# Branch A's K and V projection moved out of the projection phase and issued between the batches of the stick-breaking phase

## The chip, the cores and the metric

The kernel runs as one program on the 8 cores of a Trainium2 chip. Each core handles one of the two batch elements (cores 0 to 3 the first, 4 to 7 the second) and owns every fourth block of 128 query rows of it, 16 blocks in all. No core waits for another inside the program. The metric is the time in microseconds (us) of the slowest core.

## What is computed

`reference.py` is one decoder block on sequences of 8192 tokens plus a leading block of 128 (padding and 16 meta tokens), model width 1024. The part that matters here:

```python
xn = _rmsnorm(x, norm_w)
proj = jnp.einsum('bld,dp->blp', xn, w_in)
qa, ka, va, za, qbq, kbk, vbv, zb, gates = jnp.split(proj, SPLIT_POINTS, axis=-1)
oa = _merge_heads(_stick_breaking(_heads(qa, 8), _heads(ka, 8), _heads(va, 8)))
...
# _stick_breaking, for each query block against all earlier keys:
log_1m = jnp.where(visible, jax.nn.log_sigmoid(-z), 0.0)
later = lax.cumsum(log_1m, axis=3, reverse=True) - log_1m
w = jnp.where(visible, jnp.exp(jax.nn.log_sigmoid(z) + later), 0.0)
```

The stick-breaking attention (branch A) needs K and V (`ka`, `va`) of all 65 blocks of 128 tokens, while queries are needed only for the blocks that a core owns. Branch B is a sliding-window attention; both are gated, projected and added to the input.

## The kernel before

The program has four phases, `phase1`, `phase_sb`, `phase_swa` and `phase4`. In each, Python code emits operations into a list (`S.op`), with the tiles that each reads and writes. `Sched.run` then writes every engine's operations in exactly the order in which they were emitted, and puts a wait in front of an operation whose inputs come from another engine. An engine's queue is thus in program order, and an operation that waits holds up all that stands behind it on its engine. A phase starts when all of the phase before is done.

**Phase 1** first computes K and V of branch A for all 8320 tokens, in 17 chunks of 512 tokens (the last has 128). For a chunk, `prep_chunk` loads the transposed input (`xs`, 2 MB), ScalarE squares it, TensorE sums the squares over channels with a matrix of ones (`psr`), ScalarE makes the inverse root out of it (`Ln`, then `Exp`, line 205 and 207), and VectorE scales the input to `xw` (line 296, 8 instructions). Then TensorE projects K (4 groups of 8 matmuls, copied out of PSUM by VectorE, line 325) and V (4 groups, copied by ScalarE, line 339), in two PSUM banks that alternate; results go to DRAM (`kt_d`, `v_d`). The next chunk is prepared while this one is projected. After that the same phase prepares the own 2048 tokens (`hTo`, 4 chunks) and computes queries, gates and branch B's inputs.

**The stick-breaking phase** (`phase_sb`) goes over two halves of the heads (`hf`), 8 pairs of query blocks (`ip`), and for each pair over key blocks from the last visible one down to 0, one step for each key block. Up to NB = 4 steps form a batch; there are 160. The key blocks that a pair needs grow with it: pair 0 needs blocks 0 to 8, pair 1 blocks 0 to 16, pair 7 all. For batch `bi` the loop emits, in this order:

- for each step of it: TensorE's running sums over keys in PSUM (`e_cum`, tile `b_B`, line 576), VectorE's additions of them to the logits (`e_arg`, line 584), and, for a step of batch `bi + 2`, the logits (`e_zA`, line 547) and their copy out of PSUM (`e_zs`, line 561);
- the product with V of the batch before (`e_AV(bi - 1)`, tile `b_O`, line 604), then, with `e_load(bi + 4)`, SyncE's loads of K and V (`b_KTr`, line 528, and `b_Vr`, line 530) of a later batch into the slot that has become free;
- on ScalarE `e_E(bi + 1)` and `e_Lp(bi + 1)` (exponential and logarithm of the next batch, lines 566 and 570), and `e_W(bi)` (line 589), which needs the last addition of batch `bi`.

The sliding-window phase and `phase4` follow; the change does not touch them.

## Time and profile before

| what | us |
|---|---|
| runs: median of 2 (lowest, highest) | 2912.03 (2882.77, 2941.29) |
| the profiled execution, its own time | 2877.9 |
| span of its slowest core (core 6) | 2876.3 |
| spans of all cores | 2869.0 to 2876.3 |
| busy in that span: TensorE, VectorE, ScalarE, GpSimd | 1896.8, 1844.6, 1851.6, 171.1 |

An engine's busy time counts its instructions alone, not its waits. The stages have different limits, so that the shares over the whole span say little; the tables by stretches of time are the ones to read.

### The profile page before, as it was taken

To read this page: it belongs to the slowest core of one execution; us is meant where nothing else is said; L and a number is where in the kernel's file an instruction comes from. 1 tells how busy PE (TensorE), PEld (TensorE's weight loads), DVE (VectorE), ACT (ScalarE), POOL (GpSimd) and SP (SyncE) were. 2 spreads that over 40 slices of the span, in tenths; PEclk is the share of its full clock that TensorE was granted. 3 is DMA by queue.
4 is the path that set the end of the run, shared out by engine and by line. 5 is a ranking of instruction groups with operands and counts; after the bars stand their busy time and mean duration, and the time that the engine had idled before them with its cause. 6 is when DMAs were issued, how large, how long until landed. Compare 5 with 4: busy or idle time off the path is not lost. (4 is left out here: it accounts for less than half of the span.)

```text
span 2876.3 us, 44540 instructions; the slowest of 8 cores (2869.0 to 2876.3 us)
## 1 busy us (share of the span) xinstructions
PE 1896.8 (66%) x15183; PEld 971.6 (34%) x15408; DVE 1844.6 (64%) x2433; ACT 1851.6 (64%) x915; POOL 171.1 (6%) x213
## 2 busy tenths in 40 slices
PE   3999577985536676666666676666666666525178
PEld 1444233432313333333333333333333333214133
DVE  2454432014258888888888878888888888645344
ACT  2444323333239889898989988889989989714100
POOL 0111000000100000000000000000000000000063
PEclk9999788996779999999999999999999999955589
DMA  5655523452031111111111111111111111030593
GB/s 160 211 182 196 157 88 103 151 186 73 30 113 50 51 50 46 54 39 54 45 55 46 39 52 49 51 57 41 54 40 54 42 59 45 19 106 1 176 303 135
DMA packets 234235, 249.32 MB, mean 87 GB/s; under 512 B 16576, under 2 KB 192704, under 8 KB 233376
## 3 DMA queue, kind: packets, MB, share of 16 engines
q1 hardware_dynamic: 219568, 199.00, 23.0%
q0 software_dynamic: 12336, 39.07, 3.5%
q10 hardware_dynamic: 2112, 8.39, 0.7%
q8 instruction: 130, 2.13, 0.3%
q14 instruction: 89, 0.73, 0.1%
HBM read 196.88 MB, written 49.55 MB: 86 GB/s over the span
## 5 line engine op out<-in xcount | busy, mean ns | idle before, releaser
L576 PE MATMUL b_B<-b_Lp,b_cb 128*128 128x512 bf16 x2084 | 667.6, 386 | 547.1 <-DVE b_zs L584 509.8
L584 DVE TENSOR_TENSOR b_zs<-b_B,b_zs 128x512 f32<-128x512 f32 x1120 | 770.4, 688 | 207.9 <-PE b_O L604 126.9
L561 DVE COPY b_zs<-b_zA 128x1024 f32<-128x1024 f32 (+1 forms) x592 | 684.0, 1160 | 87.1 <-ACT b_W L589 52.5
L589 ACT ACTIVATE b_W<-b_zs 128x4096 bf16<-128x4096 f32 (+2 forms) x160 | 509.6, 3186 | 140.9 <-DVE b_zs L584 140.9
L570 ACT ACTIVATE b_Lp<-b_E 128x4096 bf16<-128x4096 f32 (+2 forms) x160 | 510.5, 3190 | 15.2 <-ACT b_E L566 0.7
L566 ACT ACTIVATE b_E<-b_zs 128x4096 f32<-128x4096 f32 (+2 forms) x160 | 508.1, 3176 | 7.6 <-DVE b_zs L561 7.6
L576 PEld LDWEIGHTS b_B<-b_Lp,b_cb 128*128 128x128 bf16 x2240 | 153.7, 96 | 875.9 <-issue 862.0
L547 PE MATMUL b_zA<-b_QT,b_KTr 128*128 128x128 bf16 x4480 | 363.7, 220 | 51.7 <-DMA b_KTr<-kt_d 39.1
L547 PEld LDWEIGHTS b_zA<-b_QT,b_KTr 128*128 128x128 bf16 x4480 | 306.5, 98 | 202.9 <-issue 68.3
L141 PE MATMUL ps<-xwo,wt 128*128 128x512 bf16 x1004 | 236.5, 395 | 11.8 <-DVE wt L276 7.7
L296 DVE SCALAR_TENSOR_TENSOR xw<-xs,nwt,R 128x512 bf16<-128x512 f32 (+1 forms) x168 | 110.0, 727 | 89.4 <-ACT R L207 89.4
L604 PE MATMUL b_O<-b_W,b_Vr 128*64 128x128 bf16 x4480 | 158.9, 223 | 0.2
L141 PEld LDWEIGHTS ps<-xwo,wt 128*128 128x128 bf16 x1024 | 103.0, 101 | 136.5 <-issue 26.0
L141 PE MATMUL ps<-xw,Wk 128*128 128x512 bf16 (+1 forms) x595 | 138.9, 389 | 14.4 <-DVE xw L296 12.8
L604 PEld LDWEIGHTS b_O<-b_W,b_Vr 128*64 128x64 bf16 x4480 | 133.4, 111 | 40.2 <-issue 40.2
L402 ACT ACTIVATE fo<-ps 128x512 bf16<-128x512 f32 x96 | 57.1, 597 | 105.0 <-PE ps L141 100.4
L618 POOL DMA_DIRECT2D oa_d<-b_oo x32 | 22.7, 712 | 1698.5 <-DVE b_oo L613 1617.8
L141 PE MATMUL ps<-Wv,xw 128*128 128x512 bf16 x508 | 114.0, 379 | 0.5
L141 PE MATMUL psr<-sq,cb 128*128 128x512 bf16 (+1 forms) x197 | 60.4, 460 | 81.4 <-ACT sq L287 81.0
L276 DVE CAST wt<-wst 128x1024 bf16<-128x1024 f32 x32 | 22.0, 692 | 135.7 <-PE ps L141 129.5
L368 ACT ACTIVATE sq<-u 128x512 bf16<-128x512 f32 x32 | 20.1, 629 | 137.3 <-DVE u L366 137.3
L325 DVE CAST kto<-ps 128x512 bf16<-128x512 f32 (+1 forms) x68 | 45.5, 668 | 93.6 <-PE ps L141 91.5
(75 smaller groups left out, 1373.0 us busy)
## 6 DMA issues: line engine op xcount, KB each, us to landing
b_KTr<-kt_d SPq DMA_DIRECT2D x144, 256.0 KB, 3.1
b_Vr<-v_d SPq DMA_DIRECT2D x144, 256.0 KB, 2.9
xs<-hT SPq DMA_DIRECT2D x16, 2048.0 KB, 14.5
wst<-w_in SPq DMA_DIRECT2D x33, 512.0 KB, 4.3
kt_d<-kto POOLq DMA_DIRECT2D x64, 128.0 KB, 6.8
v_d<-vo POOLq DMA_DIRECT2D x16, 512.0 KB, 10.6
xs<-hTo SPq DMA_DIRECT2D x4, 2048.0 KB, 11.5
g_d<-fo POOLq DMA_DIRECT2D x16, 512.0 KB, 5.2
```

The costliest lines, as they stand in the source:

```text
L141: ins = pe.matmul(out, lhsT=l, rhs=r, start=(first and i == 0), stop=(last and i == n - 1))
L296: ins = e.scalar_tensor_tensor(out=xwv[:, kc, :], in0=xsv[:, kc, :], scalar=nwt[:, kc:kc + 1], in1=R[:, b, 0:Tn], op0=ALU.mult, op1=ALU.mult)
L325: S.op("dve", lambda e, pb=pb, pp=pp, Tn=Tn, b=b: e.tensor_copy(out=kto[:, b, pp * 512:pp * 512 + Tn], in_=ps[:, pb, 0:Tn]), reads=[("ps", ...
L402: S.op("act", lambda e, pb=pb, dst=dst, fn_=fn_: e.activation(out=dst, in_=ps[:, pb, :], func=fn_), reads=[("ps", pb)], writes=[dkey])
L547: ins = e.matmul(zA[:, zb, c * 512 + hl * 128:c * 512 + (hl + 1) * 128], lhsT=KTr[:, slot, pp * NB * 128 + jb * 128:pp * NB * 128 + (jb + ...
L561: S.op("dve", lambda e: e.tensor_copy(out=zs[:, bi % 3, j * 1024 + lo:j * 1024 + hi], in_=zA[:, si % 2, lo:hi]), reads=[("zA", si % 2)], w ...
L566: S.op("act", lambda e: e.activation(out=bview(E, 0, bi), in_=bview(zs, bi % 3, bi), func=AF.Exp), reads=[("zs", bi % 3, j) for j in range ...
L570: S.op("act", lambda e: e.activation(out=bview(Lp, bi % 2, bi), in_=bview(E, 0, bi), func=AF.Ln, bias=1.0, scale=1.0), reads=["E"], writes ...
L576: S.op("pe", lambda e: e.matmul(B[:, c * 512:(c + 1) * 512], lhsT=lhs, rhs=Lp[:, bi % 2, j * 1024 + c * 512:j * 1024 + (c + 1) * 512], sta ...
L584: S.op("dve", lambda e: e.tensor_tensor(out=zv, in0=B[:, c * 512:(c + 1) * 512], in1=zv, op=ALU.add), reads=[("B", c), ("zs", bi % 3, j)], ...
L589: S.op("act", lambda e: e.activation(out=bview(W, bi % 2, bi), in_=bview(zs, bi % 3, bi), func=AF.Exp), reads=[("zs", bi % 3, j) for j in ...
L604: ins = e.matmul(O[rh * 64:(rh + 1) * 64, c * 256 + pp * 128:c * 256 + (pp + 1) * 128], lhsT=Vr[:, slot, jb * 256 + hl * 64:jb * 256 + (hl ...
```

## The change

The chunk loop for K and V leaves phase 1, with the loading of its weights. `phase_sb` gets tiles of its own for the same work in chunks of CT = 256 tokens (33, the last with 128 tokens), with one PSUM bank (`aps`, printed as `a_ps`), and two input buffers (`axs`), through which the weights are loaded first. The squares are now computed by GpSimd; both K and V are copied out of PSUM by VectorE. A Python generator `gen_A` emits a chunk in 8 pieces: the preparation (load, squares, sum of squares, inverse root, scaling), four K groups, two V groups, and the store of V. `pump(3)` at the end of every batch emits three pieces. `need_blocks`, in front of a batch's load of K and V, emits as many pieces as are still missing for its key blocks, all at once. The loads now also depend on the stores of the chunks that they read. NB falls from 4 to 3, which makes 214 batches out of the 592 steps.

```diff
-            load_w(Wk[:], "Wk", C_KA, 512, 0, 512)
-            load_w(Wv[:], "Wv", C_VA, 512, 0, 512)
             Wkv = Wk[:].rearrange("p (kc c) -> p kc c", kc=8)
-            Wvv = Wv[:].rearrange("p (kc c) -> p kc c", kc=8)
...
-            def chunk_geom(ci):
...
-            xwvs = {0: prep_chunk(T.hT, 0, 512, 0)}
-            for ci in range(17):
...
-                for pp in range(4):
-                    pb = next_ps()
...
-                if ci + 1 < 17:
-                    t1, Tn1 = chunk_geom(ci + 1)
-                    xwvs[ci + 1] = prep_chunk(T.hT, t1, Tn1, (ci + 1) % 2)
-                for bl in range(nb):
-                    pb = next_ps()
-                    S.op("pe", lambda e, pb=pb, bl=bl, xwv=xwv: _mm_group(
-                        e, ps[:, pb, :], [(xwv[:, kc, bl * 128:(bl + 1) * 128], Wvv[:, kc, :]) for kc in range(8)]),
-                        reads=["Wv", ("xw", b)], writes=[("ps", pb)])
-                    S.op("act", lambda e, pb=pb, bl=bl, b=b: e.activation(
-                        out=vo[:, b, bl * 512:(bl + 1) * 512], in_=ps[:, pb, :], func=AF.Copy),
-                        reads=[("ps", pb)], writes=[("vo", b)])
-                blk0 = t0 // 128
-                S.op("pool", lambda e, b=b, nb=nb, blk0=blk0: e.dma_start(
-                    out=T.v_d[:, blk0 * 512:(blk0 + nb) * 512], in_=vo[:, b, 0:nb * 512]),
-                    reads=[("vo", b)], writes=[("v_d", ci)], dma_key=("vo", b))
...
-        NB = 4
+        NB = 3
         NR = 5
+        CT = 256
...
+        aps = pt("a_ps", [128, 512], F32)
+        axs = sb("a_xs", [128, 2, 8 * CT], F32)
...
+        for wi, (wdst, wkey, wc0) in enumerate(((aWkv, "aWk", C_KA), (aWvv, "aWv", C_VA))):
+            for hc in range(2):
+                b = (wi * 2 + hc) % 2
+                c0 = wc0 + hc * 256
+                stg = axs[:, b, :].rearrange("p (kc c) -> p kc c", kc=8)
+                S.op("sync", lambda e, stg=stg, c0=c0: e.dma_start(
+                    out=stg, in_=T.w_in.rearrange("(kc p) c -> p kc c", p=128)[:, :, c0:c0 + 256]),
+                    writes=[("axs", b)], dma_key=("axs", b))
+                S.op("dve", lambda e, stg=stg, wdst=wdst, hc=hc: e.tensor_copy(out=wdst[:, :, hc * 256:(hc + 1) * 256], in_=stg),
+                     reads=[("axs", b)], writes=[wkey])
...
+        def gen_A():
+            for ci in range(NCH):
...
+                src = T.hT.rearrange("(kc p) t -> p kc t", p=128)[:, :, t0:t0 + Tn]
+                S.op("sync", lambda e, xsv=xsv, src=src: e.dma_start(out=xsv, in_=src), writes=[("axs", b)], dma_key=("axs", b))
+                S.op("pool", lambda e, b=b, Tn=Tn: e.tensor_tensor(out=asq[:, b, 0:8 * Tn], in0=axs[:, b, 0:8 * Tn],
+                                                                   in1=axs[:, b, 0:8 * Tn], op=ALU.mult),
+                     reads=[("axs", b)], writes=[("asq", b)])
+                S.op("pe", lambda e, sqv=sqv, Tn=Tn: _mm_group(e, aps[:, 0:Tn], [(ones, sqv[:, kc, :]) for kc in range(8)]),
+                     reads=[("asq", b), "cb"], writes=["aps"])
+                S.op("act", lambda e, Tn=Tn: e.activation(out=aRl[:, 0:Tn], in_=aps[:, 0:Tn], func=AF.Ln, bias=aeps[:, 0:1], scale=1.0 / D),
+                     reads=["aps", "aeps"], writes=["aRl"])
+                S.op("act", lambda e, Tn=Tn, b=b: e.activation(out=aR[:, b, 0:Tn], in_=aRl[:, 0:Tn], func=AF.Exp, scale=-0.5),
+                     reads=["aRl"], writes=[("aR", b)])
+
+                def f_xw(e, xsv=xsv, xwv=xwv, b=b, Tn=Tn):
+                    ins = None
+                    for kc in range(8):
+                        ins = e.scalar_tensor_tensor(out=xwv[:, kc, :], in0=xsv[:, kc, :], scalar=anw[:, kc:kc + 1], in1=aR[:, b, 0:Tn],
+                                                     op0=ALU.mult, op1=ALU.mult)
+                    return ins
+                S.op("dve", f_xw, reads=[("axs", b), "anw", ("aR", b)], writes=[("axw", b)])
+                yield
+                for pp in range(4):
+                    S.op("pe", lambda e, pp=pp, xwv=xwv, Tn=Tn: _mm_group(
+                        e, aps[:, 0:Tn], [(aWkv[:, kc, pp * 128:(pp + 1) * 128], xwv[:, kc, :]) for kc in range(8)]),
+                        reads=["aWk", ("axw", b)], writes=["aps"])
+                    S.op("dve", lambda e, pp=pp, Tn=Tn, b=b: e.tensor_copy(out=akto[:, b, pp * CT:pp * CT + Tn], in_=aps[:, 0:Tn]),
+                         reads=["aps"], writes=[("akto", b)])
+                    yield
+                S.op("pool", lambda e, Tn=Tn, b=b, t0=t0: e.dma_start(
+                    out=T.kt_d[:, :, t0:t0 + Tn].rearrange("g p t -> p g t"),
+                    in_=akto[:, b, :].rearrange("p (g t) -> p g t", g=4)[:, :, 0:Tn]),
+                    reads=[("akto", b)], writes=[("kt_d", ci)], dma_key=("akto", b))
+                for bl in range(nbk):
+                    S.op("pe", lambda e, bl=bl, xwv=xwv: _mm_group(
+                        e, aps[:, :], [(xwv[:, kc, bl * 128:(bl + 1) * 128], aWvv[:, kc, :]) for kc in range(8)]),
+                        reads=["aWv", ("axw", b)], writes=["aps"])
+                    S.op("dve", lambda e, bl=bl, b=b: e.tensor_copy(out=avo[:, b, bl * 512:(bl + 1) * 512], in_=aps[:, :]),
+                         reads=["aps"], writes=[("avo", b)])
+                    yield
+                blk0 = t0 // 128
+                S.op("pool", lambda e, b=b, nbk=nbk, blk0=blk0: e.dma_start(
+                    out=T.v_d[:, blk0 * 512:(blk0 + nbk) * 512], in_=avo[:, b, 0:nbk * 512]),
+                    reads=[("avo", b)], writes=[("v_d", ci)], dma_key=("avo", b))
+                a_state["done"] = ci + 1
+                yield
+        bgA = gen_A()
+
+        def pump(nq):
+            for _ in range(nq):
+                if next(bgA, "end") == "end":
+                    return
+
+        def need_blocks(kb_hi):
+            while a_state["done"] * CT < (kb_hi + 1) * 128 and a_state["done"] < NCH:
+                pump(1)
...
@@ -523,12 +581,14 @@
             kb_lo, kb_hi = steps[bt[-1]]["kb"], steps[bt[0]]["kb"]
             nj = kb_hi - kb_lo + 1
             slot = bi % NR
+            need_blocks(kb_hi)
+            dkeys = [(nm, ci) for nm in ("kt_d", "v_d") for ci in range(kb_lo * 128 // CT, (kb_hi * 128 + 127) // CT + 1)]
             ksrc = T.kt_d[2 * hf:2 * hf + 2, :, kb_lo * 128:(kb_hi + 1) * 128].rearrange("g p t -> p g t")
             kdst = KTr[:, slot, :].rearrange("p (g t) -> p g t", g=2)[:, :, 0:nj * 128]
-            S.op("sync", lambda e: e.dma_start(out=kdst, in_=ksrc), writes=[("KTr", slot)], dma_key=("KTr", slot))
+            S.op("sync", lambda e: e.dma_start(out=kdst, in_=ksrc), reads=dkeys, writes=[("KTr", slot)], dma_key=("KTr", slot))
             vdst = Vr[:, slot, 0:nj * 256].rearrange("p (j c) -> p j c", c=256)
             S.op("sync", lambda e: e.dma_start(out=vdst, in_=vsrc[:, kb_lo:kb_hi + 1, hf * 256:(hf + 1) * 256]),
-                 writes=[("Vr", slot)], dma_key=("Vr", slot))
+                 reads=dkeys, writes=[("Vr", slot)], dma_key=("Vr", slot))
...
                 e_E(bi + 1)
                 e_Lp(bi + 1)
             e_W(bi)
+            pump(3)
         for si in batches[nbt - 1]:
             e_AV(si)
+        pump(10 ** 6)
```

TensorE in the stick-breaking phase, around the end of a full batch. `b_B` are the running sums, `b_zA` the logits, `b_O` the product with V. Before:

```order
L547 MATMUL b_zA<-b_QT,b_KTr 128x128 x8
L576 MATMUL b_B<-b_Lp,b_cb 128x512 x2
L604 MATMUL b_O<-b_W,b_Vr 64x128 x32
L576 MATMUL b_B<-b_Lp,b_cb 128x512 x2
L547 MATMUL b_zA<-b_QT,b_KTr 128x128 x8
L576 MATMUL b_B<-b_Lp,b_cb 128x512 x4
```

and now, where `a_ps` is the projection's one PSUM bank (`a_sq` the squares, `a_Wk` a K group, `a_Wv` a V group):

```order
L607 MATMUL b_zA<-b_QT,b_KTr 128x128 x8
L636 MATMUL b_B<-b_Lp,b_cb 128x512 x2
L664 MATMUL b_O<-b_W,b_Vr 64x128 x24
L141 MATMUL a_ps<-a_Wv,a_xw 128x512 x8
L141 MATMUL a_ps<-a_sq,b_cb 128x256 x8
L636 MATMUL b_B<-b_Lp,b_cb 128x512 x2
L607 MATMUL b_zA<-b_QT,b_KTr 128x128 x8
L636 MATMUL b_B<-b_Lp,b_cb 128x512 x4
```

Between a batch's product with V and the next batch's first sums there now stand one V group and the next chunk's sum of squares (other batches have other pieces there).

SyncE's queue in the same phase, with what each load waits for (`s_pe` is TensorE's semaphore, `dq` those of transfers). Before:

```order
L528 DMA b_KTr<-kt_d 128x2x512 [waits dq55]
L530 DMA b_Vr<-v_d 128x4x256 [waits dq54,s_pe]
L528 DMA b_KTr<-kt_d 128x2x512 [waits dq53]
L530 DMA b_Vr<-v_d 128x4x256 [waits dq52,s_pe]
L528 DMA b_KTr<-kt_d 128x2x512 [waits dq51]
L530 DMA b_Vr<-v_d 128x4x256 [waits dq50,s_pe]
```

and now:

```order
L588 DMA b_KTr<-kt_d 128x2x384 [waits dq54]
L590 DMA b_Vr<-v_d 128x3x256 [waits dq53,s_pe]
L588 DMA b_KTr<-kt_d 128x2x384 [waits dq52]
L590 DMA b_Vr<-v_d 128x3x256 [waits dq51,s_pe]
L588 DMA b_KTr<-kt_d 128x2x384 [waits dq50]
L590 DMA b_Vr<-v_d 128x3x256 [waits dq49,s_pe]
L493 DMA a_xs<-hT 128x8x256 [waits dq63,s_pool,s_dve]
```

A chunk's load of its input (`a_xs`) stands behind a load of V that waits for TensorE.

## Rows read from the trace of the kernel before

**Rows 1.** Stretches: from:to, length, busy us (count) per engine, granted clock, DMA share, GB/s.

```profile
0.00:312.00 312.00, 258.27 (x1176) 115.46 (x1200) 139.00 (x210) 118.91 (x118) 45.72 (x88) 1.00 0.59 188
312.00:360.50 48.50, 14.05 (x32) 4.17 (x33) 22.30 (x34) 19.56 (x13) 0.54 (x1) 0.55 0.41 135
360.50:788.00 427.50, 322.88 (x1443) 148.26 (x1472) 109.05 (x180) 142.60 (x207) 30.11 (x56) 0.86 0.32 106
788.00:825.50 37.50, 0.00 (x0) 0.00 (x0) 13.71 (x1) 0.00 (x0) 0.00 (x0) 0.50 0.50 145
825.50:2507.00 1681.50, 1120.88 (x11263) 601.03 (x11424) 1396.37 (x1728) 1511.86 (x481) 21.24 (x30) 0.98 0.16 48
```

**Rows 2.** Timeline, first 60 us: start, length, engine, line, operation, count [idle before].

```profile
23.99 1.23 DVE L276 CAST Wv<-wst 128x2048 bf16<-128x2048 f32 x1 [2.16 <-DMA wst<-w_in]
...
34.68 3.62 ACT L287 ACTIVATE sq<-xs 128x4096 bf16<-128x4096 f32 x1
...
38.44 3.57 PE L141 MATMUL psr<-sq,cb 128*128 128x512 bf16 x8 [38.44 <-ACT sq L287]
...
43.63 5.39 DVE L296 SCALAR_TENSOR_TENSOR xw<-xs,nwt,R 128x512 bf16<-128x512 f32 x8 [18.41 <-ACT R L207]
...
49.16 9.60 PE L141 MATMUL ps<-xw,Wk 128*128 128x512 bf16 x32 [7.15 <-DVE xw L296]
...
58.60 1.89 PE L141 MATMUL psr<-sq,cb 128*128 128x512 bf16 x8
```

**Rows 3.** Timeline from 300 us, where the chunk loop ends.

```profile
301.10 2.19 DVE L296 SCALAR_TENSOR_TENSOR xw<-xs,nwt,R 128x128 bf16<-128x128 f32 x8 [0.62 <-ACT R L207]
...
311.95 3.61 ACT L287 ACTIVATE sq<-xs 128x4096 bf16<-128x4096 f32 x1
...
360.51 31.68 PE L141 MATMUL ps<-xwo,wt 128*128 128x512 bf16 x133 [7.75 <-DVE wt L276]
```

**Rows 4.** Timeline of VectorE, one full batch of the stick-breaking phase.

```profile
1353.08 1.48 DVE L584 TENSOR_TENSOR b_zs<-b_B,b_zs 128x512 f32<-128x512 f32 x2
1354.47 1.22 DVE L561 COPY b_zs<-b_zA 128x1024 f32<-128x1024 f32 x1
1356.52 1.49 DVE L584 TENSOR_TENSOR b_zs<-b_B,b_zs 128x512 f32<-128x512 f32 x2 [0.83 <-PE b_O L604]
...
1364.62 1.48 DVE L584 TENSOR_TENSOR b_zs<-b_B,b_zs 128x512 f32<-128x512 f32 x2
```

**Rows 5.** Waits of SyncE's queue, 860 to 2400 us: us in total, times, longest.

```profile
SPq L102 <- PE b_O L604: 1362.8, 146, 11.2
```

**Rows 6.** Groups of VectorE and ScalarE by shape: busy us, mean ns | idle before.

```profile
L325 DVE CAST kto<-ps 128x512 bf16<-128x512 f32 x64 | 44.3, 692 | 88.0 <-PE ps L141 85.9 <-remote 2.1
...
L325 DVE CAST kto<-ps 128x128 bf16<-128x128 f32 x4 | 1.2, 292 | 5.6 <-PE ps L141 5.6
...
L763 ACT ACTIVATE w_dn<-w_dn 128x256 f32<-128x256 f32 x32 | 13.3, 417 | 2.9
```

**Rows 7.** Groups of GpSimd by shape, the same columns.

```profile
L854 POOL TENSOR_TENSOR f_mg<-f_m 128x512 bf16<-128x512 f32 x32 | 40.5, 1265 | 48.6 <-DVE f_m L852 48.6
...
L842 POOL TENSOR_TENSOR f_br<-f_oab,f_zab 128x4096 bf16<-128x4096 bf16 x4 | 31.7, 7924 | 224.6 <-DMA f_zab<-zbs_d 224.6
```

**Rows 8.** DMA issues: count, KB each, median us from issue to landing.

```profile
v_d<-vo POOLq DMA_DIRECT2D x16, 512.0 KB, 10.6
xs<-hTo SPq DMA_DIRECT2D x4, 2048.0 KB, 11.5
...
wst<-w_in SPq DMA_DIRECT2D x4, 1024.0 KB, 8.5
f_wst<-w_br SPq DMA_DIRECT2D x4, 1024.0 KB, 5.6
...
xs<-hT SPq DMA_DIRECT2D x1, 512.0 KB, 4.1
```

**Rows 9.** Timeline from 812 us, where the stick-breaking phase's first loads are issued.

```profile
817.49 0.59 SPq L528 DMA_DIRECT2D b_KTr<-kt_d  x1
...
825.56 0.58 PE L547 MATMUL b_zA<-b_QT,b_KTr 128*128 128x128 bf16 x4 [39.12 <-DMA b_KTr<-kt_d]
```

More of the change, by code:

```diff
@@ L470, in phase_sb @@
         O = pt("b_O", [128, 512], F32)
+        aps = pt("a_ps", [128, 512], F32)
+        axs = sb("a_xs", [128, 2, 8 * CT], F32)
+        axw = sb("a_xw", [128, 2, 8 * CT], BF16)
+        asq = sb("a_sq", [128, 2, 8 * CT], BF16)
+        aRl = sb("a_Rl", [128, CT], F32)
+        aR = sb("a_R", [128, 2, CT], F32)
+        aWk = sb("a_Wk", [128, 8 * 512], BF16)
+        aWv = sb("a_Wv", [128, 8 * 512], BF16)
+        akto = sb("a_kto", [128, 2, 4 * CT], BF16)
+        avo = sb("a_vo", [128, 2, 2 * 512], BF16)
+        anw = sb("a_nw", [128, 8], F32)
+        aeps = sb("a_eps", [128, 1], F32)
+        ones = cb[:, 384:512]
         ident = cb[:, 0:128]
@@ L487, in phase_sb @@
                     qkeys.append(("QT", qi))
+        S.op("sync", lambda e: e.dma_start(out=anw[:], in_=T.nw[:, :]), writes=["anw"], dma_key="anw")
+        S.op("dve", lambda e: e.memset(aeps[:], EPS), writes=["aeps"])
+        aWkv = aWk[:].rearrange("p (kc c) -> p kc c", kc=8)
+        aWvv = aWv[:].rearrange("p (kc c) -> p kc c", kc=8)
+        for wi, (wdst, wkey, wc0) in enumerate(((aWkv, "aWk", C_KA), (aWvv, "aWv", C_VA))):
[8 more added lines that the diff above has]
+                     reads=[("axs", b)], writes=[wkey])
@@ new lines, in phase_sb @@
+        NCH = (LP + CT - 1) // CT
+        a_state = {"done": 0}
+        def gen_A():
+            for ci in range(NCH):
+                t0 = ci * CT
+                Tn = min(CT, LP - t0)
+                nbk = Tn // 128
+                b = ci % 2
+                xsv = axs[:, b, 0:8 * Tn].rearrange("p (kc t) -> p kc t", kc=8)
+                xwv = axw[:, b, 0:8 * Tn].rearrange("p (kc t) -> p kc t", kc=8)
+                sqv = asq[:, b, 0:8 * Tn].rearrange("p (kc t) -> p kc t", kc=8)
+                src = T.hT.rearrange("(kc p) t -> p kc t", p=128)[:, :, t0:t0 + Tn]
[41 more added lines that the diff above has]
+                yield
```

14 lines of the change are left out of this document (removed).

## The prediction

> **What bounds the kernel now.** I read the stretches first. The chunk loop for K and V takes the first 312 us, with TensorE busy 258 of them at full clock; it is bound by matmuls and its other engines hide behind them. The stick-breaking phase takes 1681.5 us, more than half of the span, with ScalarE busy 1512, VectorE 1396 and TensorE 1121 [rows 1]. A full batch of four steps returns after 1364.62 − 1353.08 = 11.54 us. VectorE works through it almost without a gap: a pair of additions and a copy of logits take 2.53 us, four of them 10.1. Its largest gap, 0.83 us, is where the next batch's first addition waits until TensorE is past the product with V (`b_O`) [rows 4]. So the period is a ring: VectorE's additions, then TensorE's product with V and first sums, then additions again. Whatever is put on VectorE or TensorE between two batches lengthens this ring by its own length, unless it falls into that gap. ScalarE's idle tenth can't be used by work that TensorE and VectorE have to do in the same place.
>
> SyncE matters too: 146 times its queue waited for `b_O` [rows 5]. That is the load of V that must not overwrite its slot. What stands behind it in that queue cannot start before the product with V of that very batch is done.
>
> **Removed from phase 1.** The preparation of the own tokens is what follows the chunk loop; its first square starts at 311.95 now [rows 3]. Afterwards its loads are first in line. A 2 MB load takes 11.5 us [rows 8] and two start together, so the first square comes between 15 us and the 34.68 of today's first chunk, which had four weight loads ahead of it [rows 2]; I take 22. Saved: 312 − 22 = **290** (277 to 297). What follows is the same work in the same order.
>
> **Added ahead of the first batch.** Batches 0 to 4 are loaded before the first logits, and batch 4 belongs to pair 1, which needs blocks 0 to 16. So 9 of the 33 chunks are emitted before any stick-breaking work, and TensorE takes them in that order. Now the first logits follow 8 us after the first loads (817.49, 825.56) [rows 9]. Then:
> - Start: the weights take what they take today, until 23.99 + 1.23 = 25.2 us with an issue at about 2.5, so 23; the first chunk's load and squares end some 10 later: 33.
> - A chunk is a chain through one PSUM bank. Sum of squares (8 matmuls of 256 columns, half of 1.89 plus a drain, 1.0) [rows 2], two ScalarE operations on 128x256 (0.42 each, together 0.9) [rows 6], scaling: 8 instructions between 2.19 for 128 columns [rows 3] and 5.39 for 512 [rows 2], in proportion 3.3; hand-offs of 0.14 each (49.16 against 43.63 + 5.39), some 0.4. That is 5.6.
> - A K group: matmuls 1.0 at full clock, 1.9 at half, copy 0.42 (between 0.29 and 0.69 [rows 6]), two hand-offs 0.25: 1.7 or 2.6. A V group: 1.89 or 3.57, copy 0.69, hand-offs 0.25: 2.8 or 4.5.
> - Clock: after 7.15 us without work TensorE started 32 matmuls that took 9.60 us, and after idling 8 took 3.57; the same 8 in a dense stretch took 1.89 [rows 2]. These are the 1.2 and 2.4 GHz levels. In a chunk the wait for scaling is 4.6 us, so I take two K groups at half clock, and V between its two prices: 8.6 + 6.4.
> - Sum 20.6 a chunk, 185 for nine. The loads of batches 0 to 3 stand in SyncE's queue after chunk 4 and wait until its V is stored (5, half of the 10.6 for twice the bytes), their issue takes some 6, then chunk 5's load and squares (11) begin: 23.
>
> 33 + 185 + 23 − 8 = **+233** (205 to 275).
>
> **Added between batches.** Chunks 9 to 32 (23.5 full ones) come three pieces at a time behind `b_O` of a batch, at some 60 batches. Their K and V groups have the prices above; nothing of the next batch can pass them. The preparation is the dear piece, since its load is emitted in the same place: SyncE issues it behind the load of V, hence after `b_O` (0.6); 1 MB lands in 5.6 to 8.5 us, the line between 512 KB (4.1) and 2 MB (11.5) gives 6.6, I take 6.8 [rows 8]; GpSimd squares 128x2048: by the 4096-column product 3.96, by four of the 512-column sums in float 5.06, I take 4.5 [rows 7]; the sum of squares, at half clock after such a wait, 1.9; ScalarE 0.9; scaling 3.3; five hand-offs 0.6. Together 18.6, in which TensorE and VectorE wait for a chain that runs through five queues. ScalarE has `e_W` of that batch to do, and nothing else, since the next exponential stands behind the inverse root in its queue.
>
> In 3 of 8 batches there is a preparation. Of twelve K groups three then follow it at half clock: 7.7 a chunk; V at full clock: 5.7. The next batch's sums also start at half clock: 2. To deduct: the last piece of a batch covers part of the gap (0.5 × 8/3 = 1.3), and in one case of three a V group runs beside the load (1.0). 18.6 + 7.7 + 5.7 + 2 − 2.3 = 31.7 a chunk, × 23.5 = 745; chunks 9 and 12 come where SyncE runs ahead, −14. **+731**. With the cheap ends (5.6, 4.0, full clock) a chunk is 27, which gives 620; with 8.5, 5.1 and half clock 42, which gives 970.
>
> **NB 3.** 54 more batches. If each keeps the 11.54 − 10.12 = 1.4 us of its boundary, +77. But three steps need a shorter product with V, and the 0.4 us that a copy waits for `e_W` may go: −0.08 a step on 528 full steps, −42, against 16 extra short batches at 2 us: −10. I take **+20**. The stores' new dependencies cost nothing beyond what is counted: a store lands within 11 us, and a batch is loaded four batches ahead.
>
> **Sum**, against the profiled execution's own 2877.9 us (0.2% under the faster run, 1.2% under the median of the two): 2878 − 290 + 233 + 731 + 20 = **3572**, 24% slower.
>
> **Rivals.**
> *The load hides.* If SyncE came to a chunk's load a batch earlier, load and squares would run beside the batch, and TensorE would stay at full clock: 23.5 × (10.9 + 3.9) − 14 = 334 less, 3240; without the gain in clock 3330. For it: SyncE has little to do, and the input buffer is free long before. Against it: the order, in which the load stands behind a V load that waits, and 146 such waits. Forecast of this case 3290.
>
> *Half clock throughout.* With TensorE waiting this much it may never stay at 2.4 GHz between the chunks: K 10.3, V 9.0, and 4 for the batches' own sums, a chunk 39.6; 25 for each of the first nine. 2878 − 290 + 273 + 917 + 20 = 3798. For it: where the own tokens are prepared, TensorE works 14 of 48.5 us and the granted clock is 0.55; in the stretch after, with 323 of 427, it is 0.86 [rows 1]. Against it: five of eight batches have no preparation, and the phase at two thirds busy has 0.98. The Trainium skill, TensorE: Matmul & The Clock Gate, section Loop structure matters more than you think, says that copies out of PSUM don't cost the matmuls their warmth, while a wait for a transfer ahead of each does. By that rule the K and V groups of batches without a preparation stay at full clock; no row here has them in this place.
>
> *Faster: the pieces fill gaps.* The mechanism would be that VectorE and TensorE do the pieces in time in which they idle anyway, 285 and 560 us of this phase [rows 1], and that the chunks ahead of the first batch keep today's pace (17.3 us for 512 columns, 8.7 for 256: 78). 2878 − 290 + 33 + 78 − 8 + 20 = 2711, 6% faster. VectorE's part of a chunk is 3.3 + 4 × 0.42 + 2 × 0.69 = 6.4 us, 150 in all, which would fit. It decides at 7 us a chunk: each us that a chunk adds to the ring costs 23.5, so that 2711 reaches today's time there; and with the first nine at 233, even free chunks give 2841. Against it: VectorE's idle time lies in gaps under a microsecond [rows 4], and a single preparation asks for 18. The Trainium skill, Perfetto Trace Analysis, section Optimization Strategy, holds that interleaving stages with different limits can help; what it would do here is this rival, and the trace does not bear it out.
>
> **How the numbers follow.** Sum as forecast 0.70 (3400 to 3750), half clock throughout 0.16 (3798), load hidden 0.09 (3290), gaps filled 0.03, near no change 0.02. Eight in ten lie between 3380 and 3810: the lower end takes the cheap chunk of 27 with 205 ahead (about 3410) and some of the hidden load, the upper one most of the half-clock case. 2% is about what a measurement of this kernel can tell from no change: faster 0.03, same 0.02, slower 0.95.
>
> **What would show it.** The first own square near 22 us; 9 chunks ahead of the first logits, some 240 us; then, in the first 60 of 214 batches, `b_O` followed by an `a_xs` load, a GpSimd square of 4 to 5 us, and a VectorE gap of 13 to 15 us in each of 24 places; a stick-breaking stretch after them like today's, 2.8 to 3.0 us a step. If SyncE's `a_xs` issues come well before `b_O` ends, or VectorE's gaps stay under 5 us, I am wrong, and the time is 3300 or less; if the granted clock between the chunks is near 0.5, it is near 3800.

## The result, and the profile after

The changed kernel takes 3473.45 us (median of 11 runs, 3465.66 to 3500.98) against 2881.88 of the kernel before on the same chip (10 runs): ratio 1.206, 95% interval 1.2032 to 1.2089. The profiled execution took 3471.2 us; its slowest core is core 1, with a span of 3469.7. In some runs the cores of one die have a lower granted clock and take longer: such runs are left out of all ratios and of the median of e9, where they are half, and the stages of e2, e4, e5 and e7, which ran once, are read from a core that is free of it.

Stretches of core 1: from:to, length, busy us (count) of TensorE, its weight loads, VectorE, ScalarE and GpSimd, granted clock, DMA share, GB/s.

```profile
0.00:50.00 50.00, 10.34 (x24) 3.06 (x24) 11.98 (x20) 16.39 (x11) 0.20 (x4) 0.86 0.63 181
...
551.00:795.70 244.70, 109.78 (x505) 55.82 (x506) 56.36 (x125) 9.29 (x19) 40.40 (x26) 0.70 0.17 53
795.70:1886.00 1090.30, 582.88 (x4348) 316.23 (x4347) 516.18 (x797) 429.94 (x226) 124.55 (x83) 0.79 0.18 55
1886.00:2277.60 391.60, 276.53 (x2769) 145.86 (x2767) 334.16 (x415) 367.02 (x149) 2.87 (x4) 0.99 0.16 48
2277.60:3099.50 821.90, 580.95 (x5645) 304.28 (x5645) 687.23 (x854) 761.48 (x316) 11.57 (x17) 0.97 0.17 48
```

Set against the stretches of before [rows 1]: the 312 us of the chunk loop are gone. 244.7 us now pass between the first sum of squares and the first logits, with TensorE busy less than half of them. While chunks are interleaved, up to 1886, VectorE works 47% of the time and ScalarE 39%, where they had 83% and 90%. After that the phase runs as it did: the second half of the heads takes 821.9 us.

The square of the own tokens answers to the one at 311.95 of before [rows 3]:

```profile
15.40 3.62 ACT L287 ACTIVATE sq<-xs 128x4096 bf16<-128x4096 f32 x1
```

One chunk ahead of the first logits, in the timeline: start, length, engine, line, operation [idle before, what ended it].

```profile
720.17 0.54 POOL L531 DMA_DIRECT2D v_d<-a_vo  x1 [4.86 <-DVE a_vo L527]
720.73 3.61 POOL L494 TENSOR_TENSOR a_sq<-a_xs 128x2048 bf16<-128x2048 f32 x1
724.48 1.86 PE L141 MATMUL a_ps<-a_sq,b_cb 128*128 128x256 bf16 x8 [5.65 <-POOL a_sq L494]
...
730.93 1.86 PE L141 MATMUL a_ps<-a_xw,a_Wk 128*128 128x256 bf16 x8 [4.58 <-DVE a_xw L507]
...
738.25 1.03 PE L141 MATMUL a_ps<-a_xw,a_Wk 128*128 128x256 bf16 x8 [0.68 <-DVE a_kto L516]
...
746.02 0.54 POOL L531 DMA_DIRECT2D v_d<-a_vo  x1 [4.86 <-DVE a_vo L527]
746.58 3.61 POOL L494 TENSOR_TENSOR a_sq<-a_xs 128x2048 bf16<-128x2048 f32 x1
750.33 1.86 PE L141 MATMUL a_ps<-a_sq,b_cb 128*128 128x256 bf16 x8 [5.65 <-POOL a_sq L494]
```

The squares start 0.56 us after GpSimd begins to issue the store of V of the chunk before, not when their input has landed. TensorE thus waits 5.65 us for them, and again 4.58 for the scaling; the sum of squares and the first K groups run at half clock (1.86 us against 1.03). A chunk takes 750.33 − 724.48 = 25.9 us.

One preparation between two batches:

```profile
1227.28 0.53 PE L664 MATMUL b_O<-b_W,b_Vr 128*64 128x128 bf16 x12
1227.90 0.36 SPq L590 DMA_DIRECT2D b_Vr<-v_d  x1
1228.46 0.37 SPq L493 DMA_DIRECT2D a_xs<-hT  x1
...
1234.37 3.59 POOL L494 TENSOR_TENSOR a_sq<-a_xs 128x2048 bf16<-128x2048 f32 x1 [8.40 <-DMA a_xs<-hT]
1238.11 1.87 PE L141 MATMUL a_ps<-a_sq,b_cb 128*128 128x256 bf16 x8 [10.30 <-POOL a_sq L494]
1240.08 0.47 ACT L499 ACTIVATE a_Rl<-a_ps,a_eps 128x256 f32<-128x256 f32 x1 [13.89 <-PE a_ps L141]
...
1241.51 3.26 DVE L507 SCALAR_TENSOR_TENSOR a_xw<-a_xs,a_nw,a_R 128x256 bf16<-128x256 f32 x8 [12.61 <-ACT a_R L501]
...
1244.92 1.86 PE L141 MATMUL a_ps<-a_xw,a_Wk 128*128 128x256 bf16 x8 [4.94 <-DVE a_xw L507]
...
1246.58 1.06 PE L636 MATMUL b_B<-b_Lp,b_cb 128*128 128x512 bf16 x2
1246.88 0.42 DVE L516 CAST a_kto<-a_ps 128x256 bf16<-128x256 f32 x1 [2.12 <-PE a_ps L141]
```

The load of the input is issued 0.65 us after the last product with V, behind the load of V that waited for it. From there to the end of the scaling 17.0 us pass (1227.81 to 1244.77); TensorE idles 10.30 + 4.94 of them, VectorE 12.61, ScalarE 13.89. The page sums such waits up (busy, mean ns | idle before):

```profile
L507 DVE SCALAR_TENSOR_TENSOR a_xw<-a_xs,a_nw,a_R 128x256 bf16<-128x256 f32 (+1 forms) x264 | 106.4, 475 | 390.9 <-ACT a_R L501 390.9
...
L141 PE MATMUL a_ps<-a_sq,b_cb 128*128 128x256 bf16 (+1 forms) x264 | 60.3, 407 | 360.7 <-POOL a_sq L494 360.7
```

### The profile page after: what moved, and what is told of

Same layout as the page of the kernel before. It is cut to its first block and busy times, and to the rows that moved or that the text cites. A ratio compares the mean times of both kernels' runs of the same rounds, so it can differ in the third digit from the quotient of the medians.

```text
span 3469.7 us, 47378 instructions; the slowest of 8 cores (3453.6 to 3469.7 us)
## 1 busy us (share of the span) xinstructions
PE 2066.6 (60%) x16048; PEld 1077.2 (31%) x16048; DVE 1907.8 (55%) x2691; ACT 1789.9 (52%) x1027; POOL 287.0 (8%) x227
## 5 line engine op out<-in xcount | busy, mean ns | idle before, releaser
L636 PE MATMUL b_B<-b_Lp,b_cb 128*128 128x512 bf16 x2240 | 734.2, 397 | 479.7 <-DVE b_zs L644 444.8
L649 ACT ACTIVATE b_W<-b_zs 128x3072 bf16<-128x3072 f32 (+2 forms) x214 | 521.0, 2434 | 401.7 <-DVE b_zs L644 399.9
L630 ACT ACTIVATE b_Lp<-b_E 128x3072 bf16<-128x3072 f32 (+2 forms) x214 | 521.4, 2436 | 19.9 <-ACT b_E L626 0.4
L626 ACT ACTIVATE b_E<-b_zs 128x3072 f32<-128x3072 f32 (+2 forms) x214 | 518.0, 2420 | 26.3 <-DVE b_zs L621 26.2
L507 DVE SCALAR_TENSOR_TENSOR a_xw<-a_xs,a_nw,a_R 128x256 bf16<-128x256 f32 (+1 forms) x264 | 106.4, 475 | 390.9 <-ACT a_R L501 390.9
L141 PE MATMUL a_ps<-a_xw,a_Wk 128*128 128x256 bf16 (+1 forms) x1056 | 182.2, 331 | 171.4 <-DVE a_xw L507 114.9
L141 PE MATMUL a_ps<-a_sq,b_cb 128*128 128x256 bf16 (+1 forms) x264 | 60.3, 407 | 360.7 <-POOL a_sq L494 360.7
L141 PEld LDWEIGHTS a_ps<-a_xw,a_Wk 128*128 128x128 bf16 x1056 | 110.9, 115 | 239.1 <-issue 209.3
L141 PE MATMUL a_ps<-a_Wv,a_xw 128*128 128x512 bf16 x520 | 124.5, 382 | 41.1 <-DVE a_vo L527 23.6
L494 POOL TENSOR_TENSOR a_sq<-a_xs 128x2048 bf16<-128x2048 f32 (+1 forms) x33 | 117.0, 3546 | 270.2 <-DMA a_xs<-hT 259.7
```

The source lines that it names most:

```text
L141: ins = pe.matmul(out, lhsT=l, rhs=r, start=(first and i == 0), stop=(last and i == n - 1))
L494: S.op("pool", lambda e, b=b, Tn=Tn: e.tensor_tensor(out=asq[:, b, 0:8 * Tn], in0=axs[:, b, 0:8 * Tn], in1=axs[:, b, 0:8 * Tn], op=ALU.mul ...
L507: ins = e.scalar_tensor_tensor(out=xwv[:, kc, :], in0=xsv[:, kc, :], scalar=anw[:, kc:kc + 1], in1=aR[:, b, 0:Tn], op0=ALU.mult, op1=ALU.mult)
L626: S.op("act", lambda e: e.activation(out=bview(E, 0, bi), in_=bview(zs, bi % 3, bi), func=AF.Exp), reads=[("zs", bi % 3, j) for j in range ...
L630: S.op("act", lambda e: e.activation(out=bview(Lp, bi % 2, bi), in_=bview(E, 0, bi), func=AF.Ln, bias=1.0, scale=1.0), reads=["E"], writes ...
L636: S.op("pe", lambda e: e.matmul(B[:, c * 512:(c + 1) * 512], lhsT=lhs, rhs=Lp[:, bi % 2, j * 1024 + c * 512:j * 1024 + (c + 1) * 512], sta ...
```

## The experiments

The stages of all kernels. "First half" is the stretch from the first logits to the last output store of the first half of the heads, in which all interleaved chunks fall; "a chunk" is what it takes more than 845.9 us (NB = 3 without chunks, e3), over the chunks of 256 tokens interleaved in it: 23.5, in e8 and e9 12.5.

| kernel | time, us | first logits | first half | a chunk |
|---|---|---|---|---|
| before (NB 4) | 2881.88 | 825.6 | 856.8 | |
| after | 3473.45 | 795.7 | 1482.0 | 27.1 |
| e1 load and squares a chunk earlier | 3203.07 | 754.2 | 1259.2 | 17.6 |
| e2 all chunks ahead | 3465.71 | 1389.3 | 844.4 | |
| e3 before with NB 3 | 2867.38 | 827.7 | 845.9 | |
| e4 matmuls to hold the clock | 3505.25 | 805.7 | 1479.4 | 27.0 |
| e5 the same, in both waits | 3508.55 | 792.4 | 1484.1 | 27.2 |
| e6 preparation taken apart | 3049.94 | 728.0 | 1129.6 | 12.1 |
| e7 squares on ScalarE | 3427.01 | 758.2 | 1428.8 | 24.8 |
| e8, e10 matmuls in TensorE's waits | 2791.13 | 738.6 | 855.2 | 0.7 |
| e9 those matmuls at the batch's end | 2880.94 | 738.9 | 945.3 | 8.0 |

The theory: a piece costs every wait that it meets in the place where it is emitted, since each engine takes its queue in order, and there the load's place behind a waiting load of V is the dear part. The first rival: TensorE's half clock is what costs.

**e1, load and squares of the next chunk emitted a chunk earlier.**

```diff
-                S.op("sync", ... dma_start(out=xsv, in_=src) ...)      # load of chunk ci
-                S.op("pool", ... tensor_tensor(out=asq[:, b, ...]) ...)  # its squares
+                if ci == 0:
+                    load_sq(0)
+                if ci + 1 < NCH:
+                    load_sq(ci + 1)
```

> The changed kernel, but a chunk's load and squares are emitted one chunk earlier, ahead of the preparation of the chunk before. Theory (the time is a chain through in-order queues, and its dear part is the wait for the load and the squares behind b_O, some 10 us in each of 24 places; ahead of the first logits the squares stand behind the store of V in GpSimd's queue, 5.7 us a chunk): 22 x 11.5 + some 50 for matmuls at full clock + 60 ahead of the first logits less than 3470, about 3115. Rival (what counts is the work that VectorE and TensorE got, wherever the load is issued): 3450 to 3470, no change. Second rival (half clock): 3300 or more, since the waits for the scaling remain and keep the clock down.

3203.07 (ratio 1.1083, 1.0996 to 1.117). The two lines' place was worth 270 us, most of what the theory said. Of the 88 that are missing, two parts are known. The sums of squares now take 1.03 us, but the K groups still wait 4.94 us for the scaling and run as slowly as before (58 of 132 in both kernels), so that some 26 of the 50 us for the clock came. And GpSimd's squares now run beside VectorE's scaling, which in 14 of the 33 chunks takes 5.4 or 6.6 us instead of 3.25, 37 us in all. The other 25 or so stay open.

```profile
602.75 3.61 POOL L490 TENSOR_TENSOR a_sq<-a_xs 128x2048 bf16<-128x2048 f32 x1
...
604.02 5.41 DVE L517 SCALAR_TENSOR_TENSOR a_xw<-a_xs,a_nw,a_R 128x256 bf16<-128x256 f32 x8 [2.36 <-ACT a_R L511]
...
1136.44 3.25 DVE L517 SCALAR_TENSOR_TENSOR a_xw<-a_xs,a_nw,a_R 128x256 bf16<-128x256 f32 x8 [2.70 <-ACT a_R L511]
...
1139.84 1.86 PE L141 MATMUL a_ps<-a_xw,a_Wk 128*128 128x256 bf16 x8 [4.94 <-DVE a_xw L517]
```

**e2, nothing interleaved.**

```diff
+        pump(10 ** 6)
         for bi in range(min(NR, nbt)):
             e_load(bi)
```

> The changed kernel, but all 33 chunks are emitted ahead of the first batch, none between batches. Theory (between batches the pieces hide behind nothing, a chunk costs there about what it costs alone, 25 to 27 us): the 24 chunks cost 24 x 25.4 = 610 ahead instead of about 630 between batches, 3430 to 3470, no change. Rival (the batches hide a good part of the pieces): well over the changed kernel, 3600 or more. Second rival (the pieces also spoil the batches' own pace, by the clock): 3300 or less.

3465.71, and 3427.1 on core 5, whose stages are read: with all 33 chunks in a row ahead of the first logits the program is no slower than the change. The first half, now without pieces, takes 844.4 us, which confirms the 845.9 of e3 as what to compare with. The first sum of squares and the first logits of core 5:

```profile
550.97 1.87 PE L141 MATMUL a_ps<-a_sq,b_cb 128*128 128x256 bf16 x8 [59.53 <-POOL a_sq L494]
...
1389.25 0.63 PE L607 MATMUL b_zA<-b_QT,b_KTr 128*128 128x128 bf16 x4
```

A chunk costs (1389.25 − 550.97) / 32.5 = 25.8 us there and 27.1 between batches. In sum the interleaving, as written, hides nothing. The two costs are made up differently: in a row the squares wait for GpSimd's store, between batches the load comes late. With the load early, in e1, a chunk costs (754.2 − 552.7) / 9 = 22.4 us in a row and 17.6 between batches, so the batches do hide some 5 us of it there.

**e3, the kernel before with NB = 3.**

```diff
-        NB = 4
+        NB = 3
```

> The kernel before with batches of 3 steps instead of 4, nothing else. The forecast priced this at +20 us (from -10 to +77). By the second half of the heads in the trace after, which has no pieces of the projection any more, 821.9 against 825.3 us: -7 us, so 2870 to 2880. If each of the 54 new batches kept the boundary of 1.4 us: 2955.

2867.38, ratio 0.9919 (0.9871 to 0.9966): 17 us faster, where I had +20. First a line of VectorE in the kernel before, at the start of a batch of four, where its second wait was 0.43 us after the 0.83 of [rows 4]; then VectorE at the same place in e3, and ScalarE in e3:

```profile
1358.43 1.22 DVE L561 COPY b_zs<-b_zA 128x1024 f32<-128x1024 f32 x1 [0.43 <-ACT b_W L589]
```

```profile
1354.82 1.49 DVE L584 TENSOR_TENSOR b_zs<-b_B,b_zs 128x512 f32<-128x512 f32 x2 [0.61 <-PE b_B L576]
1356.22 1.22 DVE L561 COPY b_zs<-b_zA 128x1024 f32<-128x1024 f32 x1
```

```profile
1353.18 2.75 ACT L589 ACTIVATE b_W<-b_zs 128x3072 bf16<-128x3072 f32 x1
...
1355.84 2.75 ACT L566 ACTIVATE b_E<-b_zs 128x3072 f32<-128x3072 f32 x1
...
1358.68 2.76 ACT L570 ACTIVATE b_Lp<-b_E 128x3072 bf16<-128x3072 f32 x1
...
1361.45 2.76 ACT L589 ACTIVATE b_W<-b_zs 128x3072 bf16<-128x3072 f32 x1
```

VectorE waits 0.61 us at a batch's start instead of 0.83 + 0.43. A batch returns after 8.27 us, the sum of its three activations: ScalarE no longer idles, and a step takes 2.76 us instead of 11.54 / 4 = 2.89.

**e4 and e5, further matmuls to hold the clock.** Their results are overwritten. e4 has 24 ahead of each sum of squares; e5, from chunk 9 on:

```diff
+                if ci >= 9:
+                    S.op("pe", lambda e: _mm_group(e, aps[:, :], [(ones, cb[:, 0:512]) for _ in range(42)]), ...)
                 S.op("pe", ... sum of squares ...)
                 ...
+                if ci >= 9:
+                    S.op("pe", lambda e: _mm_group(e, aps[:, :], [(ones, cb[:, 0:512]) for _ in range(18)]), ...)
                 for pp in range(4):
```

> The changed kernel with 24 extra matmuls of 512 columns (products with constants, overwritten) ahead of each chunk's sum of squares, in TensorE's wait for load and squares; they take 5 to 10 us of a wait of 9 to 13. Theory (the clock is a small part of a chunk): sum of squares, one K group and the batch's first sums come at full clock, 2 to 3 us a chunk, 3370 to 3420. Rival (half clock is the main cost): 3250 or less. If the extra matmuls don't fit into the wait ahead of the first logits (5.7 us), 20 to 40 us come on top.

> From chunk 9 on, 42 further matmuls of 512 columns with the matrix of ones are issued on TensorE ahead of each sum of squares and 18 ahead of each first K group; their results are overwritten and nothing else is changed. By the theory (the preparation's chain through five queues sets the time, the clock only adds to it) they fit into the two waits of 10.3 and 4.9 us, the sum of squares and the K groups after it run at 1.03 instead of 1.86 us, and each chunk gets 2.5 to 3.5 us shorter: 24 of them 60 to 85, so about 3405 (3385 to 3425). By the rival that the low clock between the chunks is what costs (half clock throughout), the whole of the stretch speeds up and the time falls to 3250 or less. If the further matmuls don't hold the clock, it stays at 3470 or above, and the sum of squares still takes 1.86.

e4, 3505.25, settled nothing: its matmuls ended 1.7 us or more before the squares did in all places between batches but one, and the eight matmuls of a sum of squares still took 1.86 us in most places. In e5 they reached further. The interleaved stretch of core 5, of after and then of e5:

```profile
787.86:1880.00 1092.14, 584.23 (x4347) 317.24 (x4345) 516.08 (x797) 429.94 (x226) 124.57 (x83) 0.79 0.18 55
```

```profile
792.36:1882.00 1089.64, 841.38 (x5773) 425.41 (x5771) 511.79 (x792) 428.21 (x226) 124.01 (x82) 0.97 0.18 55
```

The granted clock rises from 0.79 to 0.97, and the stretch is 2.5 us shorter. My own 60 to 85 us don't come: on this core the further matmuls outlast the squares in at least 8 of 23 places, by 0.9 to 2.6 us. In the six places where they end 0.5 to 1.8 us before the squares, TensorE comes to the next sums 1.8 us sooner than in the change (the mean). What the clock alone would give is thus not measured, but the rows of the change bound it. Between its batches 23 of 24 sums of squares and 32 of 96 K groups took up to 1.87 us instead of 1.03, at most 46 us. The batches' own sums and logits took 425 and 234 ns a matmul instead of the 392 and 224 of e3, at most 32. Of the 636 us that the chunks add to the first half the clock is then an eighth at most (an estimate from these rows), and the rival that it is what costs falls.

**e6, every step of the preparation apart.** Load and squares two chunks ahead, the inverse root between two K groups of the chunk before, the scaling between its V groups:

```diff
+                load_sq(ci + 2)
                 k_group(0); yield
                 k_group(1); yield
+                rstd(ci + 1); yield
                 k_group(2); yield
                 k_group(3); yield
                 v_group(0); yield
+                scale_x(ci + 1); yield
                 v_group(1); yield
```

> The preparation is taken apart and its steps placed apart: load and squares of chunk c+2 are emitted at the start of chunk c, the sum of squares and inverse root of chunk c+1 between its second and third K group, the scaling of chunk c+1 between its two V groups, nine pieces a chunk in all, so that no step waits in the place where it is emitted. By the theory (what a chunk costs between batches is its matmuls and copies in series, plus every wait that a step meets in the place where it stands in the queues) a chunk costs 4.5 + 5.5 + 4 = 14 us between batches instead of 26.8 and some 17 instead of 25 to 27 ahead of the first logits: first logits near 712, 3110 in all (3040 to 3180). By the rival that the load's place in the queue was all there was to gain, it stays where the early load alone put it, 3200. By a second rival, GpSimd's squares, which now run beside the batches, hold up VectorE's additions by up to 3.6 us a chunk: 3195, with longer additions in the trace.

3049.94, ratio 1.0576 (1.053 to 1.0621), 60 us better than expected: 12.1 us a chunk. The load's place was not all, since e1, with the load early, needs 17.6. VectorE's additions aren't held up by squares beside them, so the second rival falls too; in e6 a pair takes its 1.48 us:

```profile
1209.28 3.60 POOL L494 TENSOR_TENSOR a_sq<-a_xs 128x2048 bf16<-128x2048 f32 x1 [13.15 <-DMA a_xs<-hT]
...
1210.05 1.48 DVE L686 TENSOR_TENSOR b_zs<-b_B,b_zs 128x512 f32<-128x512 f32 x2
```

**e7, squares back on ScalarE.**

```diff
-                S.op("pool", lambda e, ...: e.tensor_tensor(out=asq[...], in0=axs[...], in1=axs[...], op=ALU.mult), ...)
+                S.op("act", lambda e, ...: e.activation(out=asq[...], in_=axs[...], func=AF.Square), ...)
```

> One part of the change is undone: the squares are made by ScalarE, as before the change, in the same place; all else stays. By the theory, between batches the preparation shortens by the difference of the two durations (3.55 against about 1.9 us): 39 over 23.5 chunks. Ahead of the first logits the squares of the next chunk no longer stand behind the store of V in GpSimd's queue, so that TensorE's wait of 5.65 us there falls to about 0.9, eight times, and the sum of squares and one K group after it run at full clock: 50. Together about 3383 (3360 to 3420), first logits near 745. By the rival that squares on ScalarE hold up the next batch's exponentials by as much as they save, the stretch between batches stays at 26 to 27 us a chunk, and the time is 3425 or more.

3427.01, and 3371.6 on core 1, whose stages are read. There the first logits come 37 us earlier than in the change, counted from the first sum of squares (207.2 against 244.5), and the first half is 53 shorter: 90 in all, as expected, with a little less ahead and more between. TensorE's wait ahead of a sum of squares is now this:

```profile
696.28 1.03 PE L141 MATMUL a_ps<-a_sq,b_cb 128*128 128x256 bf16 x8 [1.05 <-DVE a_vo L526]
...
709.52 1.86 PE L141 MATMUL a_ps<-a_xw,a_Wk 128*128 128x256 bf16 x8 [0.68 <-DVE a_kto L515]
...
718.46 1.03 PE L141 MATMUL a_ps<-a_sq,b_cb 128*128 128x256 bf16 x8 [1.05 <-DVE a_vo L526]
```

**e8 and e9, the same matmuls in two places.** Even in e6 a chunk costs 12.1 us, more than the 8.0 of phase 1 (a square every 16.04 us there, for 512 tokens; the prediction had 17.3). What is left are matmuls and copies in VectorE's ring. e8 is the kernel before with NB = 3; phase 1 keeps its first 10 chunks, the other 13 (of 256) are interleaved, in parts, where TensorE waits for an addition:

```diff
+KEEP = 10
...
-            for ci in range(17):
+            for ci in range(KEEP):
...
                 if nxt:
                     e_zA(nxt[0])
+                if piece:                  # a full batch; a part of the current piece's matmuls
+                    bg_pe(FRACS[idx] if not (bg["cur"] and bg["cur"]["late"]) else (0.0, 0.5, 1.0)[idx])
                 for c in acts:
                     e_arg(si, c)
...
+            if piece:
+                bg_act()                   # inverse root, on ScalarE
             e_W(bi)
+            if piece:
+                bg_fin()                   # one copy of 512 columns; stores, loads, GpSimd's squares and scaling
```

> The kernel before with NB = 3, in which only the last 13 chunks of 256 tokens (6.25 of the 17 chunks of phase 1) are interleaved, and not between the batches: the matmuls of two K groups, of one V group or of one sum of squares are spread over the three steps of a batch, each part behind a step's logits, where TensorE waits 0.69 us for VectorE; one copy of 512 columns is issued on VectorE at the batch's end, where it idles about 0.6 us; the inverse root is issued on ScalarE ahead of the batch's last exponential; squares and scaling are made by GpSimd, loads come two chunks ahead; the norm weight is multiplied into the K and V weights instead of the input. By the theory (interleaved work costs what it adds to the ring of the engines that wait for each other, and nothing where an engine waits anyway) a chunk costs 0.9 us on ScalarE, which has no idle time left at NB = 3, and some 0.3 in each of five batches, 2.5 in all, instead of 8.7 in phase 1: 2867 - 6.25 x 17.3 + 13 x 2.5 + 5 = 2796 (2780 to 2825). By the rival that the matmuls lengthen the steps by their own time (9 us a chunk at full clock) nothing is gained: 2865 to 2885. By a second rival that GpSimd, at twice the work, comes late, TensorE waits for it inside the batches, and the time is above 2885.

> The same kernel as e8, unchanged, for an interval: 2788 to 2792 is expected of its undisturbed runs, a ratio of 0.967 to the kernel before, and against the 2867 of NB = 3 alone 2.7% less.

e8's profiled execution took 2788.35. e10, the same kernel again, has a median of 2791.13 (6 runs) and a ratio of 0.9674 (0.9635 to 0.9713) to the kernel before: 3.3% faster than before, and by the ratios of both to the kernel before 2.5% faster than NB = 3 alone. A chunk costs 0.7 us between the first logits and the end of the half, less than the 2.5 expected; the first logits come 89 us earlier than in e3. e9 moves the matmuls back to the batch's end, and the inverse root with them, behind the batch's last exponential:

```diff
-                if piece:
-                    bg_pe(...)             # behind each step's logits
...
             for si in batches[bi - 1]:
                 e_AV(si)
+            if piece:
+                bg_pe(1.0)
...
-            if piece:
-                bg_act()
             e_W(bi)
             if piece:
+                bg_act()
                 bg_fin()
```

> The kernel of the experiment before, with the same pieces in the same batches, but all matmuls of a piece are issued together at the batch's end, behind the product with V, as the change does it; copies, preparation and everything else stay where they are (the inverse root stands behind the batch's last exponential). It tells the place of the matmuls apart from the rest of that version (early loads, preparation taken apart, GpSimd scaling). By the theory (matmuls cost nothing where TensorE waits for VectorE, and their own length between the batches) each chunk adds two K pairs of 2.1, two V groups of 1.9 and a sum of squares of 1.05, 9 us, less the some 0.2 that the ring of VectorE leaves: 8 x 13 = 105, so about 2790 + 100 = 2890 (2870 to 2905). By the rival that taking the preparation out of the path was what made it cheap, and the place within the batch matters little, it is within 25 us of 2790.

The lowest of its 8 runs is 2877.05, the ratio 0.9983 (0.995 to 1.0016): the whole gain is gone, 90 us in the first half, 7.2 a chunk, near the 8 expected. The granted clock of the first half is 0.98 in both. First TensorE's wait for an addition in e3, then a step of e8 with a piece in that place, then the end of a batch of e9:

```profile
1358.18 0.59 PE L576 MATMUL b_B<-b_Lp,b_cb 128*128 128x512 bf16 x2 [0.69 <-DVE b_zs L584]
```

```profile
1121.92 0.61 PE L727 MATMUL b_zA<-b_QT,b_KTr 128*128 128x128 bf16 x8
1122.37 0.82 PE L631 MATMUL a_ps<-a_xw,a_Wk 128*128 128x256 bf16 x6
1122.39 1.48 DVE L764 TENSOR_TENSOR b_zs<-b_B,b_zs 128x512 f32<-128x512 f32 x2
...
1123.22 0.59 PE L756 MATMUL b_B<-b_Lp,b_cb 128*128 128x512 bf16 x2
1123.79 1.22 DVE L741 COPY b_zs<-b_zA 128x1024 f32<-128x1024 f32 x1
...
1124.92 1.48 DVE L764 TENSOR_TENSOR b_zs<-b_B,b_zs 128x512 f32<-128x512 f32 x2
```

```profile
1153.15 0.86 PE L784 MATMUL b_O<-b_W,b_Vr 128*64 128x128 bf16 x24
1153.94 1.90 PE L631 MATMUL a_ps<-a_Wv,a_xw 128*128 128x512 bf16 x8
...
1155.68 0.59 PE L756 MATMUL b_B<-b_Lp,b_cb 128*128 128x512 bf16 x2
1155.95 0.69 DVE L596 CAST a_vo<-a_ps 128x512 bf16<-128x512 f32 x1 [2.66 <-PE a_ps L631]
...
1156.56 1.48 DVE L764 TENSOR_TENSOR b_zs<-b_B,b_zs 128x512 f32<-128x512 f32 x2
```

In e8 six matmuls run while VectorE adds, the next sums start without a wait, and a step keeps its 2.53 us (1122.39 to 1124.92 for the next addition). In e9 the same kind of work stands ahead of the next batch's sums; VectorE idles 2.66 us, copies the piece, and only then adds.

## Why the prediction was right, and which terms were mis-sized

3572 was forecast, 3473 measured, within the range and on the forecast's side. The mechanism held: the load stands behind a load of V that waits for `b_O`, a preparation is a chain through five queues in which TensorE and VectorE wait (e1), and the batches hide nothing of it in sum (e2). The terms:

| term | forecast | measured |
|---|---|---|
| removed from phase 1 | −290 | 15.40 − 311.95 = −296.6 |
| ahead of the first logits | +233 | 795.69 − (825.56 − 296.55) = +266.7 |
| between batches | +731 | 1482.0 − 845.9 = +636.1 |
| NB 3 | +20 | −14.4 (−10.9 in the first half, from e3; −3.5 in the second, from after) |
| the phases after | 0 | +1.6 |
| sum on 2877.9 | 3572 | 3471.3 |

The errors partly cancel: +34 ahead of the first logits against −95, −34 and −7. Without that the time would have been some 3437, still within the range.

- **Ahead of the first logits** the forecast's "sum 20.6 a chunk" was too low. It let the squares of the next chunk be done in time; they stand behind the store of V in GpSimd's queue, 5.65 us, and three K groups rather than two run slowly. e7 shows the first part: without GpSimd in it, a chunk takes 718.46 − 696.28 = 22.2 us. The second has no known cause: in e7, where the wait for the squares is gone, 31 of the 36 K groups run slowly, against 26 in the change. The wait of SyncE's loads was over-priced, at 23: TensorE stood 19.41 us there instead of 5.65, 13.8 more.

```profile
699.22 1.86 PE L141 MATMUL a_ps<-a_sq,b_cb 128*128 128x256 bf16 x8 [19.41 <-POOL a_sq L494]
```

- **Between batches** the preparation took 17.0 instead of 18.6: the squares 3.59 for 4.5, the load 6.2 for 6.8 (its median in the page). That is 38 of the 95 us. Some 20 more lie in the five of eight batches that hold groups alone: as a rule TensorE came to the next sums 4.24 us (three K), 4.50 (two V), 5.09 (two K, one V) or 6.21 (one K, two V) after the product with V, 0.4 to 0.6 less than by my prices. I charged each group its copy and hand-offs, but the next batch's sums don't wait for the copy of the last one (1246.58 and 1246.88 above); that this is the reason is argued from the order and wasn't tried by itself. The other 37 stay open.
- **NB 3** had the wrong sign. My working gave −10 and I took +20, towards the +77 of a boundary that stays at 1.4 us; in e3 the boundary is 8.27 − 3 × 2.53 = 0.68 us. That ScalarE would then have no idle time left I had not seen.
- **The rivals.** "The load hides": e1 is that kernel, 3203; my price for it, 3290, was 87 us too high, 34 of them by the term of NB 3 and 36 by the stretch between batches (449 priced, 1259.2 − 845.9 = 413 measured). "Half clock throughout": the granted clock was 0.79, between batches a third of the K groups and no V group ran slowly, and raising the clock to 0.97 in e5 doesn't bring the time back. "Gaps filled": in sum the change has none of it (e2), but in e8 they are, at 0.7 us a chunk. What I held against it, that VectorE's gaps are under a microsecond, speaks against whole pieces and not against parts of one. The Trainium skill, Perfetto Trace Analysis, section Optimization Strategy, says that interleaving stages with different limits may improve performance: e10 agrees, with 0.9674, while the change and e9, with 1.206 and 0.998, don't; the rule says nothing of the place, which decides here.

## What to carry to other kernels

Background work that is emitted into in-order queues cost next to nothing here only where the engine that runs it was already waiting for another (e8, 0.7 us a chunk); between two batches it cost most of its length (e9, 7.2 us more for some 9 of matmuls), and a step that waited there cost its wait on every engine behind it. So take a chain apart by queue, emit each step one period ahead of its user (the load first, past any wait in its queue), cut the matmuls to the length of the waits, and look at which engine sets the period of a batch. Before that, move all of it ahead in one run: if the time doesn't change, nothing was hidden in sum.
